# Two mixture-of-experts stages: routing and expert loop in one program block, and another order of the weight loads

### What does this kernel compute?

```python
def hier_moe_2(h, w_rg, b_rg, w_re, b_re, w_gate, w_up, w_down):
    ...
    gp = jax.nn.softmax((hf @ w_rg + b_rg).astype(jnp.float32), axis=-1)
    g_p, g_i = lax.top_k(gp, 1)
    ...
    ep = jax.nn.softmax(el_sel, axis=-1)
    e_p, e_i = lax.top_k(ep, TOP_K_EXPERT)
    e_p = e_p / jnp.sum(e_p, axis=-1, keepdims=True)
    weights = g_p[:, None] * e_p
    expert_idx = g_i[:, None] * EXPERTS_PER_GROUP_2 + e_i
    ...
    for e in range(N_EXPERTS_2):
        he = jax.nn.silu(hf @ w_gate[e]) * (hf @ w_up[e])
        y = y + combine[:, e:e + 1] * (he @ w_down[e])
    return y.reshape(B, S, D)
```

### What does the change do?

The routing functions of each engine are handed to the expert loop and run at the start of its program block, so the block boundary between them is gone. Tile 1's rows are gathered with an index of their own (`second_of`), which is made and sent ahead of the full index table; VectorE does four more small operations for it and TensorE a few small matmuls. The number of used tiles is read behind a semaphore. In the second block's `out_rows` the loads of `early` are sent ahead of the wait for the split weights. `late` waits for parts of the routing. In the second block's loop the gate and up weights of expert t are sent ahead of the down weights of expert t - 1.

```diff
@@ out_rows @@
                 if not centred:
                     sp.dma_start(gain_cols[0], gain_cols[1]).then_inc(wr_in, 16)
+                    early(sp)
                     sp.wait_ge(lo_ready, 2 * KD - READY)
                 for to, of in loads:
                     sp.dma_start(to, of).then_inc(vec_in, 16)
-                if early:
+                if centred and early:
                     early(sp)
@@ route: GpSimd, TensorE @@
+            pool.wait_ge(k.rows_stored, 16 * TT)
+            pool.wait_ge(xg_ready, 2)
+            pool.wait_ge(second_index, 1)
...
+                if n % 4 == 3:
+                    ins.then_inc(picked_x, 1)
+                if n == 0:
+                    pe.wait_ge(second_ready, 1)
+                    for g in range(GROUPS):
+                        for tt in range(TT):
+                            ins = pe.matmul(tbank[g * S:(g + 1) * S, NT:NT + 1], second_oh[:, tt, :], k.c("tok")[:, tt:tt + 1],
+                                            start=(tt == 0), stop=(tt == TT - 1))
+                    ins.then_inc(second_picked, 1)
@@ route: VectorE @@
+            step(dve.scalar_tensor_tensor(second_rank[:], ranks[:, :, 1], 1.0, M[:, :, 1], ALU.add, ALU.mult))
+            dve.tensor_tensor(second_oh[:], bc(k.c("iota")[:, 1:S + 1], 1, TT), bc(second_rank[:], 2, S),
+                              ALU.is_equal).then_inc(second_ready, 1)
...
+            dve.wait_ge(second_picked, 1)
+            second = tbank[0:GROUPS * S, NT:NT + 1]
...
+            dve.tensor_scalar(k.used[:], cum[0:1, E - 1:E], float(E), None, ALU.add).then_inc(used_ready, 1)
@@ experts_moving: SyncE @@
-                used = sp.value_load(k.used[0:1, 0:1], min_val=E, max_val=NT)
-
                 def load(e, t):
+                    load_gu(e, t)
+                    load_dn(e, t)
...
+                routing.sync(sp)
                 late(sp)
-                for t in range(R, E):
-                    load(t, t)
+                used = routing.used(sp)
+                load_gu(R, R)
+                for t in range(R + 1, E):
+                    load_gu(t, t)
+                    load_dn(t - 1, t - 1)
+                load_dn(E - 1, E - 1)
@@ experts_moving: GpSimd, TensorE (experts alike) @@
+                routing.gpsimd(pool)
                 pool.indirect_dma_start(xg[1][:], None, parts, bass.IndirectOffsetOnAxis(
-                    ap=k.tok_of[:, 1:2], axis=0), bounds_check=GROUPS * SEQ - 1, oob_is_err=False).then_inc(x_in[1], 16)
+                    ap=routing.second_of[:], axis=0), bounds_check=GROUPS * SEQ - 1, oob_is_err=False).then_inc(x_in[1], 16)
+                pool.wait_ge(routing.index_ready, 1)
+                used = routing.used(pool)
...
+                routing.tensor(pe)
                 pe.sem_inc(x_turned, 1)
+                used = routing.used(pe)
                 every_tile(pe, used, tile)
@@ second_block @@
         def late(sp):
+            sp.wait_ge(routing.picked_x, 2)
             for e in (5, 6):
                 sp.dma_start(w2[e][:], d["dn2"][e]).then_inc(w2_in[e], 16)
+            sp.wait_ge(routing.tok_done, 1)
+            sp.wait_ge(routing.exp_ready, 2)
             sp.dma_start(w1[6][1][:], d["gu2"][6][:, 5 * 2 * FF:]).then_inc(w1_in[6], 16)
```

More of the change, by code:

```diff
@@ L7 @@
 from contextlib import ExitStack, nullcontext
+from dataclasses import dataclass
 import numpy as np
@@ L1782, in first_loads, with route @@
         sp.dma_start(w2[e][:], w_dn[e]).then_inc(w2_in[e], 16)
-def route(k, name, E, G, S, lg, ctx, loads, retired, row_tile):
+def route(k, name, E, G, S, lg, ctx, loads, retired, row_tile, banks):
     nc = k.nc
@@ L1826, in route @@
         pos, q, over, own = (k.sb(s, f"{name}_{n}", [P, 2, TT]) for n in ("pos", "q", "over", "own"))
-        first_rank = k.sb(s, f"{name}_first_rank", [P, TT])
-        first_oh = k.sb(s, f"{name}_first_oh", [P, TT, S])
+        first_rank, second_rank = (k.sb(s, f"{name}_{n}_rank", [P, TT]) for n in ("first", "second"))
+        first_oh, second_oh = (k.sb(s, f"{name}_{n}_oh", [P, TT, S]) for n in ("first", "second"))
         ohr = k.sb(s, f"{name}_ohr", [P, 2, TT, S])
         ohj = k.sb(s, f"{name}_ohj", [P, 2, TT, NT])
-        rbank, totals, tbank = (k.ps(s, f"{name}_{n}") for n in ("rbank", "totals", "tbank"))
@@ L1832, in route @@
-        pick = [k.ps(s, f"{name}_pick{h}") for h in range(2)]
+        rbank, totals, tbank, pick = banks
         (step_d, diff_ready, exp_ready, m_ready, rank_done, oh_ready, tok_done, bits_ready, xg_ready, first_ready, picked_x,
-         xT_ready) = (
+         used_ready, index_ready, second_ready, second_picked, second_index) = (
             k.sem(f"{name}_{n}") for n in ("step", "diff", "exp", "mready", "rank", "oh", "tok", "bits", "xg", "first", "pick",
-                                           "first_xT"))
@@ L1837, in route @@
[L1837 to L1855, removed]
-                for tt in range(TT):
[L1857 to L1939, removed]
-                step(dve.scalar_tensor_tensor(base[:], cum[:], E - 1.0, extra[:], ALU.add, ALU.subtract))
-                step(dve.tensor_tensor(picked[:].rearrange("p i t e -> p i (t e)"), flat, bc(rbank[:, 0:TT * E], 1, 2), ALU.mult))
-                step(dve.reduce_sum(pos[:], picked[:], AX))
-                step(dve.tensor_tensor(pairs, both, bc(base[:], 1, 2 * TT), ALU.mult))
-                step(dve.reduce_sum(tile[:], picked[:], AX))
-                step(dve.tensor_tensor(past[:].rearrange("p i t j -> p (i t) j"), bc(pos[:].rearrange("p i t -> p (i t)"), 2, J),
-                                       bc(full[:], 1, 2 * TT), ALU.is_ge))
-                step(dve.reduce_sum(q[:], past[:], AX))
-                step(dve.tensor_scalar(over[:], q[:], 1.0, None, ALU.min))
-                step(dve.tensor_tensor(tile[:], tile[:], own[:], ALU.subtract))
-                step(dve.tensor_tensor(tile[:], tile[:], over[:], ALU.mult))
-                step(dve.tensor_tensor(own[:], own[:], q[:], ALU.add))
-                step(dve.tensor_tensor(tile[:], tile[:], own[:], ALU.add))
-                step(dve.scalar_tensor_tensor(r[:], q[:], -float(S), pos[:], ALU.mult, ALU.add))
-                for i in range(2):
-                    step(dve.tensor_tensor(ohj[:, i], bc(k.c("iota")[:, 0:NT], 1, TT), bc(tile[:, i], 2, NT),
-                                           ALU.is_equal))
-                    step(dve.tensor_tensor(ohj[:, i], ohj[:, i], bc(k.c("tok"), 2, NT), ALU.mult))
-                    dve.tensor_tensor(ohr[:, i], bc(k.c("iota")[:, 0:S], 1, TT), bc(r[:, i], 2, S),
-                                      ALU.is_equal).then_inc(oh_ready, 1)
-                step(dve.tensor_scalar(k.used[:], cum[0:1, E - 1:E], float(E), None, ALU.add))
-                dve.wait_ge(tok_done, 1)
-                if GROUPS == 1:
-                    step(dve.tensor_scalar(k.tok_of[:], tbank[0:S, 0:NT], float(NO_TOKEN), None, ALU.add))
-                else:
-                    step(dve.tensor_scalar(k.tok_of[:], tbank[:, 0:NT], float(GROUPS), k.c("row_half"), ALU.mult, ALU.add))
-                    step(dve.tensor_scalar(empty[:], tbank[:, 0:NT], -0.5, float(NO_ROW), ALU.is_gt, ALU.mult))
-                dve.wait_ge(exp_ready, 2)
@@ new lines, in route, with used_tiles, loads_of_routing, clear_and_fill @@
+                                           "used", "index", "second", "second_picked", "second_index"))
+        def used_tiles(eng):
+            eng.wait_ge(used_ready, 1)
+            return eng.value_load(k.used[0:1, 0:1], min_val=E, max_val=NT)
+        def loads_of_routing(sp):
+            loads(sp)
+        def clear_and_fill(pool):
+            for sem in retired[1]:
+                pool.sem_clear(sem)
+            for x in k.xg:
+                pool.memset(x[:], 0.0).then_inc(xg_ready, 1)
+            pool.wait_ge(k.rows_stored, 16 * TT)
+            pool.wait_ge(xg_ready, 2)
+            pool.wait_ge(second_index, 1)
@@ new lines, in exponentials @@
+        def exponentials(act, xT_v, xT_s):
+            act.activation(ones[:], k.c("ones"), ACT.Copy).then_inc(bits_ready, 1)
+            act.activation(before[:], k.c("before"), ACT.Copy).then_inc(bits_ready, 1)
+            act.activation(full[:], k.c("iota")[:, 1:J + 1], ACT.Copy, scale=float(S)).then_inc(bits_ready, 1)
+            act.wait_ge(diff_ready, 1)
+            act.activation(g_exp[:], g_diff[:], ACT.Exp).then_inc(exp_ready, 1)
+            act.wait_ge(diff_ready, 2)
+            act.activation(gap_exp[:], gap[:], ACT.Exp).then_inc(exp_ready, 1)
+            for h, signal in enumerate((xT_v, xT_s)):
+                act.wait_ge(picked_x, h + 1)
+                act.activation(k.xT[0][:, h * XH:(h + 1) * XH], pick[h][:, 0:XH], ACT.Copy).then_inc(signal, 1)
@@ new lines, in choose_experts, with first_best, down, choose @@
+        def choose_experts(dve):
+            step = Chain(dve, step_d)
+            def first_best(x, best, down, key, onehot, n):
```

(131 more changed lines are left out.)

45 lines of the change are left out of this document (35 added, 10 removed).

### What did one profiled run look like?

One profiled execution on the slowest core, in us unless ns is written; L12 is line 12 of the kernel. 1 busy time (PEld: TensorE's weight loads), 2 busy tenths in 40 slices (PEclk: granted clock), 3 DMA queues, 4 the chain that ended last, 5 costly groups with the idle time before them and its releaser, 6 DMA issues. The chain is left out here.

```text
span 1415.1 us, 24923 instructions
## 1 busy us (share of the span) xinstructions
PE 1240.7 (88%) x9948; PEld 952.9 (67%) x9948; DVE 698.9 (49%) x1267; ACT 467.5 (33%) x1026; POOL 419.2 (30%) x348
## 2 busy tenths in 40 slices
PE   7998768969999378899999999999998959999881
PEld 6776445868888277659979878778786745554440
DVE  5697794454444567563745637682333351111113
ACT  4543244224333464442252343423322311211110
POOL 5364310301110243113324234234443203332223
PEclk9998989979999689999999999999998979999996
DMA  7200093159998603101303122322131799999985
GB/s 281 92 28 1 11 334 113 82 223 347 378 382 308 221 22 119 60 2 66 119 33 119 61 86 65 122 90 71 50 119 63 284 418 389 423 424 424 426 369 187
DMA packets 65781, 262.26 MB, mean 185 GB/s; under 512 B 9016, under 2 KB 18872, under 8 KB 52865
## 3 DMA queue, kind: packets, MB, share of 16 engines
q1 hardware_dynamic: 54848, 233.73, 42.9%
q0 software_dynamic: 9024, 20.67, 4.2%
q10 hardware_dynamic: 1792, 6.29, 1.2%
HBM read 241.38 MB, written 29.43 MB: 191 GB/s over the span
## 5 line engine op out<-in xcount | busy, mean ns | idle before, releaser
L1686 POOL TENSOR_TENSOR block_w_lo<-block_w,block_w_hi 128x512 fp32r<-128x512 f32 x100 | 135.9, 1361 | 209.0 <-ACT block_w_hi L1661 209.0
L2420 PE MATMUL e_gu<-e_w,r_xT 128*64 128x256 f32 x896 | 107.9, 396 | 17.8 <-DMA e_w<-in_gu 15.3
L1661 ACT ACTIVATE block_w_hi<-block_w 128x512 fp32r<-128x512 f32 x100 | 63.0, 631 | 177.4 <-PE dil_bank L255 114.3
L253 PE MATMUL dil_bank<-block_w_hi,xT_hi 128*128 128x512 f32 x288 | 116.3, 404 | 4.4 <-PEq L811 4.4
L254 PE MATMUL dil_bank<-block_w_lo,xT_hi 128*128 128x512 f32 x288 | 114.3, 397 | 0.0
L255 PE MATMUL dil_bank<-block_w_hi,xT_lo 128*128 128x512 f32 x288 | 114.2, 396 | 0.0
L2420 PEld LDWEIGHTS e_gu<-e_w,r_xT 128*64 128x64 f32 x896 | 65.3, 142 | 51.8 <-DMA e_w<-in_gu 17.2
L253 PEld LDWEIGHTS dil_bank<-block_w_hi,xT_hi 128*128 128x128 f32 x288 | 77.5, 269 | 8.5 <-issue 4.7
L255 PEld LDWEIGHTS dil_bank<-block_w_hi,xT_lo 128*128 128x128 f32 x288 | 77.5, 269 | 4.1
L254 PEld LDWEIGHTS dil_bank<-block_w_lo,xT_hi 128*128 128x128 f32 x288 | 77.7, 270 | 3.8
L2482 DVE TENSOR_TENSOR e_prod<-e_sg,e_gu 128x128 f32<-128x128 f32 x32 | 9.2, 288 | 134.8 <-ACT e_sg L2514 134.8
(11 more groups left out here) (535 smaller groups left out, 3041.7 us busy)
## 6 DMA issues: line engine op xcount, KB each, us to landing
e_w<-in_gu SPq DMA_DIRECT2D x44, 2048.0 KB, 20.1
e_w<-in_dn SPq DMA_DIRECT2D x48, 1024.0 KB, 21.1
block_w<-in_w_dil SPq DMA_DIRECT2D x9, 2048.0 KB, 7.8
block_w<-in_w_out SPq DMA_DIRECT2D x4, 2048.0 KB, 9.7
block_w<-in_w_gates SPq DMA_DIRECT2D x4, 2048.0 KB, 11.0
w_t<-in_w_in_t SPq DMA_DIRECT2D x12, 512.0 KB, 3.7
slot_rows<-blank SPq DMA_DIRECT2D x12, 512.0 KB, 5.9
slot_rows<-e_y ACTq DMA_DIRECT2D x16, 384.0 KB, 9.1
```

The source lines that it names most:

```text
L253: pe.matmul(out, lhs[0], rhs[0], start=first, stop=False)
L1661: act.activation(wh[:, j % RING, 0:width[i]], k.w[:, slot, c, 0:width[i]], ACT.Copy).then_inc(hi_ready, 1)
L1686: pool.tensor_tensor(wl[:, j % RING, 0:width[i]], k.w[:, (q0 + i) % 2, c, 0:width[i]], wh[:, j % RING, 0:width[i]].bitcast(F32), ALU.subtr ...
L2420: ins = pe.matmul(gubank[t % 2][g * S:(g + 1) * S, 0:2 * FG], xT[t % 2][:, turned_at(c):turned_at(c) + S], w1_piece(slot.of[t], w, 2 * FG) ...
```

### How fast was the old version?

| what | value |
|---|---|
| median of 3 runs (range) | 1417.51 us (1416.06 to 1422.27) |
| the profiled execution's own time | 1417.06 us |
| its span | 1415.1 us |
| busy share PE, DVE, ACT, POOL | 88%, 49%, 33%, 30% |
| GB/s moved, 1080 to 1100 us | 1 |
| GB/s moved, 1100 to 1120 and 1120 to 1140 us | 259, 404 |
| GB/s moved, 1140 to 1160 and 1160 to 1180 us | 421, 359 |
| GB/s moved, 1180 to 1200 us | 424 |
| start of the second block's gate and up matmuls of two tiles in a row | 1200.21, 1206.54 us |
| last SyncE loads in `out_rows` ahead of `early` | 1073.88 us (gain columns), 1106.42 us (gain vector) |
| loads of gate and up weights of the second block's experts 2 and 3 | sent at 1128.67 us |
| last matmul group of the second block starts | 1384.25 us, 1.96 us long |

### Did it help?

New time over old: 0.9933, so faster.

| | before | after |
|---|---|---|
| median | 1417.58 us (5 runs, 1416.06 to 1422.27) | 1408.95 us (5 runs, 1407.33 to 1410.73) |
| ratio to before | | 0.9933, 95% interval 0.9916 to 0.995 |
| the profiled execution's own time | 1417.06 us | 1408.95 us |
| its span | 1415.1 us | 1406.7 us |

The change makes the kernel 8.6 us faster. In another set of executions the same changed kernel took 1407.6 us against 1420.11 us (ratio 0.9901, interval 0.9868 to 0.9935).

A forecast was written before the change was run, and what follows sets the result against it. The prediction took the second block's experts to be bound by weight transfers and the first block by TensorE. Head 7 us, tail 2.5 us and first block 3 us sum to 12.5 us, so 1405 us, range 1399 to 1412.

The forecast's parts named there:

- What bounds the kernel: Second block's experts: bound by weight transfers at 424 GB/s; the end moves by the transfer stream's gain plus what stands behind.
- Head of the stream: Second block: earlier loads remove backlog, new gaps cost time, the gather wait goes and the queue stands less; 7 us gained.
- the backlog: Second block at 1128.67 us: 3.1 MB of early loads, gain vector and rows not yet moved; 7.3 us that vanishes.
- new gaps: Second block's transfer stream, near 1139 and 1155 us: idle stretches that the change opens, costing some 3 us.
- The dry stretch: Second block: with gate and up weights first, the queue no longer stands until down weights go at 1174.70 us; about 3 us.
- Tail of the stream: End of second block: down weights become the last transfers, with about 3 us of TensorE behind instead of 5.7; 2.5 us gained.
- First block: First block, bound by TensorE: tile 1 loses a 1.46 us wait on the gather and one barrier goes; 3 us gained.
- VectorE's new steps: First block's routing: extra steps on VectorE cost under 1 us, set against the removed barrier.
- The way to the other side: Early transfers delay output projection inputs, longer VectorE chain delays both routings, stream still waits for free slots; about 1421 us.

The follow-up runs named there:

- a third kernel with the same first block: The changed kernel with the second block's first six weight loads put back behind the wait for the split projection weights; 1411.61 us, ratio 0.9936 to before.

### Why was the prediction right, and which of its terms were off?

The prediction was 1405 us (range 1399 to 1412); measured were 1408.95 us against 1417.58 us. In what follows a stretch is cut at the same instructions in every kernel and read from one trace each.

**Main cause.** The kernel got faster because the stream of expert weights in the second block ends sooner. It sets the end there: the engines move 422 to 424 GB/s and the last expert's gate and up matmuls wait for their load. From the down loads of experts 2 to 4 to those matmuls the kernel took 236.84 us before and 228.97 us after, 7.9 us less (228.81 us in a second trace of the changed kernel). Behind them nothing changed (36.98 and 36.60 us). Of the two parts that were tried alone, the order of the loads is the one that works by itself: with the new order alone, put into the kernel before, the stretch took 232.71 us, 4.1 us less, and the kernel 1414.75 against 1420.11 us; with the old order put back into the changed kernel it took 232.18 us, 3.2 us more. With the early gather of tile 1's rows undone the stretch was 4.2 us longer, with the head start undone 2.1 us. These add up to more than 7.9 us, so the parts overlap. Joining routing and loop in one block was not tried alone, so its own share is not shown.

**What bounds the kernel** was right: the prediction said that the end moves by what the transfer stream gains. The sharpest proof is the gather of tile 1, put back to its late place in the second block: TensorE then waits 5.15 us near 1167 us, the transfers fall to 269 GB/s for 10 us, and the stretch, which ends 200 us later, is 4.2 us longer.

**Head of the stream, 7 us expected, 5.9 us measured** (7.9 less the 2 us of the tail). The mis-sized term is the backlog. The prediction took it as 3.1 MB, 7.3 us, at 1128.67 us and let it vanish, against 3 us for new gaps, so 4.3 us net. Its 3.1 MB also count the fourth store of token rows, 0.5 MB, which is sent only at 1140.56 us. And the changed kernel does not use all of its head start: the early loads end by about 1100 us, and then the engines stand nearly idle until the next loads may go (66 GB/s from 1108 to 1116 us), while in the kernel before they worked on at full rate and took off part of the backlog before the down loads were sent at 1141 us. What was moved from the projection's first small load to those down loads, before and then in the second trace of the changed kernel, whose stretch is about as long (the last number of a row is GB/s, the third from the end the granted clock):

```profile
1073.00:1141.28 68.28, 62.51 (x384) 51.28 (x384) 20.87 (x36) 20.02 (x37) 15.84 (x13) 0.87 0.51 205
```

```profile
1073.50:1141.12 67.62, 61.86 (x384) 50.68 (x384) 20.86 (x36) 20.01 (x37) 15.83 (x13) 0.90 0.61 239
```

That is 14.0 and 16.2 MB, so the backlog was worth 2.2 MB, 5.2 us at 424 GB/s. In the 25 us behind it 420 GB/s became 378, so the new gaps cost 2.5 us. The net is 2.7 us by this sum; with the early loads put back behind their wait in the changed kernel the stretch was 2.1 us longer. The dry stretch from 25 to 35 us behind the down loads, priced at 3 us, was about right: 310 GB/s became 416, which at 424 GB/s is 2.5 us. These pieces give 5.2 us of the 5.9; the rest is within the rounding of such windows or not explained.

By itself the head start was worth nothing: in the kernel before it gave a ratio of 0.9996. There the backlog had covered a gap that now opened: 15 to 20 us behind the down loads of experts 2 to 4 the engines moved 161 GB/s instead of 416, while the queue waited to send the down loads of experts 5 and 6. After that it still stood at the next down load until 1176.42 us (262 GB/s against 310 from 25 to 35 us). In the changed kernel the down loads of experts 5 and 6 go 2.3 us sooner, since they wait only for a part of the routing, and the first gap is smaller (311 GB/s).

**Tail of the stream, 2.5 us expected, about 2 us measured.** The prediction expected less work of TensorE behind the stream's last byte, about 3 us instead of 5.7. Up to the end of the last matmuls it is about 4 us (1374.1 to 1378.2 us) instead of about 6 (1380.1 to 1386.2 us), so the gain is there and both sizes were too low. It comes about because the down load of about 1 MB that used to go ahead of the last gate and up load now goes behind it, so the last gate and up matmuls start sooner; from their start on the kernel takes as long as before. In the 5 us ahead of and the 5 us behind their start the changed kernel's engines move 298 and 139 GB/s, before 221 and 48: 0.84 MB more, 2.0 us at 424 GB/s. With the new order alone it is 0.9 MB.

**First block, 3 us expected, 2.0 us measured in this pair of traces** (164.16 to 162.12 us from the routing's first load to the next stage's). This pair is the low end: two more traces with the first block as before took 164.4 and 166.2 us, four more with it changed 161.4 to 162.2 us. So the term of 3 us is not shown to be too large, but it is not made up as the prediction had it. TensorE's rows before, and then after:

```profile
307.31 6.87 PE L247 MATMUL r_pick<-r_first_oh,x_res 128*64 128x96 f32 x128 [0.95 <-DVE r_first_oh L1934]
317.61 4.21 PE L2139 MATMUL e_gate<-r_xT,e_w 128*64 128x96 f32 x64 [1.96 <-DVEq L2180]
```

```profile
306.33 1.55 PE L248 MATMUL e_xbank<-r_first_oh,x_res 128*64 128x96 f32 x16 [0.95 <-DVE r_first_oh L1945]
307.81 1.44 PE L1880 MATMUL e_gate<-consts,r_second_oh 128*96 128x1 f32 x8
309.19 7.21 PE L248 MATMUL e_xbank<-r_first_oh,x_res 128*64 128x96 f32 x112
317.79 2.86 PE L2175 MATMUL e_gate<-r_xT,e_w 128*64 128x96 f32 x64
```

A bracket is the wait ahead of a row. The wait of 1.46 us on the gather is gone, and so is the wait of 1.96 us ahead of tile 0's gate matmuls, where the block boundary stood. The prediction set only VectorE's new steps against the boundary and left out TensorE's: the matmuls that make tile 1's index cost 1.4 us between tile 0's picks. The picks also took longer (8.8 us instead of 6.9, at a mean granted clock of 0.65 for most of them instead of 0.79), and the gate matmuls then took less (2.9 us instead of 4.2, at 1.00 instead of 0.65). So tile 0's gate matmuls start 17.8 us into the routing instead of 16.7, and tile 1's transposes 23.3 us instead of 25.0.

**The sum.** The three terms measured give 5.9 + 2 + 2.0 = 9.9 us, 12.5 were expected. The two sets of executions gave 8.6 and 12.5 us; that the second equals the forecast is luck. What lies between 9.9 us and the traces' difference of 8.4 us is in stretches whose work is the same in both kernels: the unchanged middle of the kernel took 607.9 us before and 614.3 and 611.7 us in two traces of the changed kernel, and 608.1 us in a third kernel with the same first block; the output projection's stage took 68.3, 64.8 and 67.6 us. One stage of 24 us in the middle ran at a mean granted clock of 0.93 in the first trace of the changed kernel and 1.00 in the second. Whether the change makes a long middle more frequent is not shown. The prediction had no term for this.

**The way to the other side** that the prediction named (early transfers delay the projection) didn't come: with them the projection's stage took 64.8 and 67.6 us, before 68.3. The fairest pair is the kernel before with the early loads alone and with the new load order alone: both ran this stage at a mean granted clock of 0.90, and it took 67.51 and 67.49 us.

### What carries over to other kernels?

Where a stream of loads sets the end, look for the stretches where it runs dry, and follow each back to the wait at the head of the queue: a load that could go but stands behind one that can't is moved ahead of it, and an engine's early wait counts if it holds back a buffer's release (here 4.2 us for a wait of 5.15 us). A head start alone was worth nothing here, since the next loads of the queue waited for something else anyway; try it together with what feeds the queue after it. For a gain of a few microseconds in a long kernel, compare stretches cut at the same instructions, since the total moves by as much between executions.

### What did the runs show of the hardware that was not expected?

Unchanged work of some 610 us took 607.9 to 614.5 us in eight executions. Single stages of it take one of two lengths, 1.5 to 1.6 us apart (23.9 or 25.5 us for one), at a mean granted clock of 1.00 or 0.93. The difference of 6.6 us is larger than what any single part of the change is worth.

In the filled part of the stream the issuing instruction itself gets long. SyncE's timeline of the changed kernel:

```profile
1244.61 0.33 SPq L2387 DMA_DIRECT2D e_w<-in_dn  x1
1248.46 0.33 SPq L2382 DMA_DIRECT2D e_w<-in_gu  x1
1250.93 6.66 SPq L2387 DMA_DIRECT2D e_w<-in_dn  x1
1257.64 3.31 SPq L2382 DMA_DIRECT2D e_w<-in_gu  x1
```

In the loop an issue takes 0.33 to 0.43 us up to 1248 us, from 1251 us on mostly 2 to 11 us, with about 40 us from issue to landing at the end (39.02 us in the chain). The queue seems to take no more then, and the issuer stands; it seems to have cost nothing here, since the stream was full.
